# The rotary position embedding's half swap, moved from TensorE products to transfers between SBUF partitions

**Profiler page.** One profiled execution on the slowest core, in us unless ns is written; L12 is line 12 of the kernel. 1 busy time (PEld: TensorE's weight loads), 2 busy tenths in 40 slices (PEclk: granted clock), 3 DMA queues, 4 the chain that ended last, 5 costly groups with the idle time before them and its releaser, 6 DMA issues.

```text
span 3307.5 us, 46343 instructions
## 1 busy us (share of the span) xinstructions
PE 3270.7 (99%) x17122; PEld 2764.9 (84%) x17122; DVE 2292.4 (69%) x3654; ACT 1550.9 (47%) x2488; POOL 256.8 (8%) x302
## 2 busy tenths in 40 slices
PE   8999999999999999999999999999999999999999
PEld 6878888888998889878887898889887788878897
DVE  5777876568877767678755677567666886567574
ACT  4455434445544444345744444344434575444344
POOL 1000000000000000028200000000000670000000
PEclk9999999999999999999999999999999999999999
DMA  4333332333333333332222333333332232223332
GB/s 147 90 90 89 102 106 83 102 105 102 102 102 90 89 102 102 87 96 87 93 89 64 90 102 98 96 99 102 89 112 83 90 103 77 77 77 96 107 98 83
DMA packets 424926, 314.08 MB, mean 95 GB/s; under 512 B 15448, under 2 KB 421648, under 8 KB 424736
## 3 DMA queue, kind: packets, MB, share of 16 engines
q1 hardware_dynamic: 421264, 301.44, 30.5%
q0 software_dynamic: 2896, 8.49, 0.9%
q10 hardware_dynamic: 576, 1.64, 0.1%
HBM read 309.40 MB, written 2.13 MB: 94 GB/s over the span
## 4 chain that ended last, share of the span: by engine, by line
PE 90%; DVE 3%; POOL 3%; issue 2%; ACT 2%; DMA 0%; DVEq 0%; SPq 0%; ACTq 0%; POOLq 0%
PE G L828 63%; PE B L877 7%; PE G L877 6%; POOL arena L3459 2%; PE G L1094 2%; PE G L1047 1%; PE B L817 1%; PE B L711 1%; PE B L739 1%; PE G L1071 1%; PE G L762 1%; PE B L1094 1%; DVE w_lo L2462 1%; PE G L817 1%; PE G L1113 1%
## 5 line engine op out<-in xcount | busy, mean ns | idle before, releaser
L1526 ACT ACTIVATE w_hi<-raw 128x1024 fp32r<-128x1024 f32 x421 | 445.7, 1059 | 834.2 <-PE G L828 770.5
L2462 DVE TENSOR_TENSOR w_lo<-raw,w_hi 128x1024 fp32r<-128x1024 f32 x422 | 523.9, 1242 | 417.8 <-ACT w_hi L1526 409.0
L828 PE MATMUL G<-y_hi,w_hi 128*128 128x512 f32 x1824 | 719.4, 394 | 1.5 <-DVE w_lo L2462 1.4
L828 PE MATMUL G<-y_hi,w_lo 128*128 128x512 f32 x1824 | 710.3, 389 | 0.0
L828 PE MATMUL G<-y_lo,w_hi 128*128 128x512 f32 x1824 | 710.0, 389 | 0.0
L828 PE MATMUL G<-xn_hi,w_hi 128*128 128x512 f32 x1504 | 590.4, 393 | 3.5 <-DVE w_lo L2462 3.5
L828 PE MATMUL G<-xn_hi,w_lo 128*128 128x512 f32 x1504 | 585.7, 389 | 0.0
L828 PE MATMUL G<-xn_lo,w_hi 128*128 128x512 f32 x1504 | 585.4, 389 | 0.0
L828 PEld LDWEIGHTS G<-y_hi,w_hi 128*128 128x128 f32 x1824 | 342.4, 188 | 81.6 <-issue 10.0
L828 PEld LDWEIGHTS G<-y_lo,w_hi 128*128 128x128 f32 x1824 | 342.5, 188 | 73.2 <-issue 3.6
L828 PEld LDWEIGHTS G<-y_hi,w_lo 128*128 128x128 f32 x1824 | 342.4, 188 | 71.7
(11 more groups left out here) (585 smaller groups left out, 5886.0 us busy)
## 6 DMA issues: line engine op xcount, KB each, us to landing
raw<-in_w_in SPq DMA_DIRECT2D x128, 512.0 KB, 4.5
raw<-in_ffn_w_gate SPq DMA_DIRECT2D x88, 512.0 KB, 4.0
raw<-in_ffn_w_up SPq DMA_DIRECT2D x88, 512.0 KB, 5.2
raw<-in_ffn_w_down SPq DMA_DIRECT2D x64, 512.0 KB, 4.3
raw<-in_w_mlp_up SPq DMA_DIRECT2D x32, 512.0 KB, 4.5
raw<-in_w_mlp_down SPq DMA_DIRECT2D x32, 512.0 KB, 4.0
raw<-in_xa_wkv SPq DMA_DIRECT2D x32, 512.0 KB, 4.4
raw<-in_w_out SPq DMA_DIRECT2D x24, 512.0 KB, 4.0
```

The costliest lines, as they stand in the source:

```text
L828: m = pe.matmul(bank[:, 0:n], a[:, k, kt, :], b[:, kt * S:kt * S + n], start=(kt == tiles[0] and t == 0), stop=(kt == tiles[-1] and t == 2))
L1526: act.activation(weights_part(w_hi, n + 1, k), raw_part(n + 1, k), ACT.Copy).then_inc(s_whi, 1)
L2462: dve.tensor_tensor(weights_part(w_lo, n + 1, k), raw_part(n + 1, k), weights_part(w_hi, n + 1, k).bitcast(F32), ALU.subtract).then_inc(s_ ...
```

**Timings so far.**

| | before |
|---|---|
| time, median of 3 runs (lowest to highest) | 3308.68 us (3308.37 to 3308.93) |
| profiled execution: time, span | 3309.34 us, 3307.5 us |
| PE busy (TensorE products) | 3270.7 us, 99% of the span |
| DVE busy (VectorE) | 2292.4 us, 69% |
| ACT busy (ScalarE) | 1550.9 us, 47% |
| POOL busy (GpSimd) | 256.8 us, 8% |
| granted TensorE clock | 1.0 in the whole span |
| SyncE's queue q1 | 301.44 MB, its packets 30.5% of 16 engines' span |
| a weight load of 512 KB (`in_w_in`), issue to landing | 4.5 us median |
| one selection round of block 3, 128x512 (MAX8, MATCH_VALUE_LOAD, MATCH_REPLACE8) | 0.69 + 0.09 + 0.68 us |

**Reference program.**

```python
SEQ, HEAD_DIM, N_HEADS, IDX_HEADS = 512, 64, 8, 4

def apply_rope(t, cos, sin):          # t (B,S,H,d); rotate-half rotary
    half = tf.shape[-1] // 2
    t1, t2 = tf[..., :half], tf[..., half:]
    return jnp.concatenate([t1 * c - t2 * s, t2 * c + t1 * s], axis=-1)

for l in range(2):
    x = x + 0.5 * swiglu(rms_norm(x), ...)
    h = rms_norm(x)
    (a_val, a_gate, b_gate, c_gate, b_h, q, k, v, q_idx, k_idx, w_idx) = split(h @ w_in[l])
    y_a = conformer_conv(a_val, a_gate, ...)            # 31 taps
    y_b = short_gated_conv(b_gate, c_gate, b_h, ...)    # 3 taps
    q, k, q_idx, k_idx = (apply_rope(t, cos, sin) for t in (q, k, q_idx, k_idx))
    # in each block of 128 queries: score = sum over 4 indexer heads of w * relu(q_idx k_idx),
    # causal mask, top 128 keys, softmax attention over those keys alone
    y_c = dsa_attention(q, k, v, q_idx, k_idx, w_idx)
    x = x + concatenate([y_a, y_b, y_c]) @ w_out[l]
    x = x + memory_cross_attention(...)
    x = x + 0.5 * swiglu(rms_norm(x), ...)
```

**Modification.** The ten permutation products of a layer go; only the indexer key's two remain. In their place four transfers of 32x512 each, issued on the queue of the weight loads, write a tile with its 32-row halves swapped into one of four buffers; the sign of the swap goes into the sine table (`swap_sign`). The transfers of a pair's first tile are issued before the load that comes two pairs later, after waiting for that tile's evacuation; those of its second tile come after that load, when the pair is evacuated. VectorE's `rope` waits for the transfer and reads the swapped tile from SBUF instead of PSUM, and comes ahead of `index_scores`. The four buffers share their place with `v_key`, so the first evacuation of values waits for the rotation of key tile 2. The selection rounds are dealt out anew: block 2 has one round in each of panels 18 to 24; block 3 has two rounds in panel 25 and 14 in the attention steps (before: five in panels 21 to 24 and 11 in the steps).

```diff
...
@@ -263,7 +263,8 @@
         z_v, z_a = signal("s_z_vector"), signal("s_z_act")
         split_a, split_v = signal("s_split_hi"), signal("s_split_lo")
         trig_v, trig_a = signal("s_angles"), signal("s_sines")
-        rope_v = signal("s_rope")
+        rope_v, rope_a = signal("s_rope"), signal("s_rope_tile_evacuated")
+        s_swap = [sem(f"s_swapped_tile{t}") for t in range(4)]
         conv_v, conv_a, conv_p = signal("s_conv_vector"), signal("s_conv_act"), signal("s_conv_pool")
         dsa_v, dsa_a = signal("s_dsa_vector"), signal("s_dsa_act")
         kv_a = signal("s_memory_keys_act")
@@ -336,7 +337,8 @@
         v_key = [at(x * T, 512) for x in (18, 19, 20, 21)]
         w_tok = small[:, 128:144].rearrange("p (t h) -> p t h", h=4)
         rstd_tok = small[:, 240:244]
-        rope_part = at(17 * T, T)
+        rope_parts = [at(x * T, T) for x in (18, 19, 20, 17)]
+        key_rope_part = at(20 * T, T)
 
         av = [at(22 * T + k * (S + 30), S + 30) for k in range(2)]
         hc = [at(24 * T + 60 + k * (S + 2), S + 2) for k in range(2)]
@@ -427,13 +429,13 @@
         rotations |= {first_panel["q"] + 2 + t: [("q", t)] for t in range(4)} | {first_panel["k"] + 2 + t: [("k", t)] for t in range(4)}
         index_heads = {p + i: (b, (2 * i, 2 * i + 1)) for b, p in ((1, 5), (2, 10), (3, 16)) for i in range(2)}
         selections = {p: (1, range(*r)) for p, r in {6: (0, 1), 7: (1, 3), 8: (3, 7), 9: (7, 11), 10: (11, 15), 11: (15, 16)}.items()}
-        selections |= {p: (2, range(*r)) for p, r in {12: (0, 3), 13: (3, 4), 14: (4, 7), 15: (7, 10)}.items()}
-        selections |= {p: (2, range(2 * p - 26, 2 * p - 24)) for p in range(18, 21)}
-        selections |= {p: (3, range(*r)) for p, r in {21: (0, 1), 22: (1, 2), 23: (2, 3), 24: (3, 5)}.items()}
+        selections |= {p: (2, range(*r)) for p, r in {12: (0, 4), 13: (4, 6), 14: (6, 7), 15: (7, 9)}.items()}
+        selections |= {p: (2, range(p - 9, p - 8)) for p in range(18, 25)}
+        selections |= {25: (3, range(0, 2))}
         mean_step, square_step, root_step = 20, 23, 25
         short_step = 2
         kv_pause = (19, 20)
-        last_selection = {i: n for n, i in enumerate((0, 1, 3, 5, 7, 9, 11, 13, 15, 17, 19), 5)}
+        last_selection = {i: n for n, i in enumerate((-2, 0, 1, 3, 4, 5, 7, 8, 9, 11, 13, 15, 17, 19), 2)}
 
         PARTS_OF_SUM = {"norm": (0, 1), "both": (2, 3)}
 
@@ -496,6 +498,19 @@
             kind_, t = key
             return {"q": lambda: cut(qkv, t), "k": lambda: cut(qkv, 4 + t), "qi": lambda: cut(qi, t), "ki": lambda: ki}[kind_]()
 
+        swaps = [(l, key) for l in range(2) for key in [("qi", 0), ("qi", 1)] + [(x, t) for x in "qk" for t in range(4)]]
+
+        swap_at = {"qi": (1, 3), "q": range(4), "k": range(4)}
+
+        def swap_of(key):
+
+            return swap_at[key[0]][key[1]]
+
+        def swapped(l, key):
+
+            x = swap_of(key)
+            return s_swap[x], 64 * (1 + [s for s in swaps if swap_of(s[1]) == x].index((l, key)))
+
         cross_steps = [(x, b) for x in range(4) for b in range(NB)]
         head_at = {3: 0, 9: 1, 12: 2, 15: 3}
 
@@ -581,8 +596,31 @@
         def _(sp):
             load_x(sp, 0)
             load_x(sp, 1)
+
+            def swap(m, k):
+
+                for l in range(2):
+                    for name, kind in (("qidx", "qi"), ("q", "q"), ("k", "k")):
+                        i = m - P0[f"{name}{l}"]
+                        if not 0 <= i < NPAIR[f"{name}{l}"]:
+                            continue
+                        key = (kind, 2 * i + k)
+                        if k:
+                            sp.wait_ge(s_free, m + 1)
+                        else:
+                            sp.wait_ge(rope_a.sem, rope_a.at(l, *key))
+                        earlier = [x for x in swaps[:swaps.index((l, key))] if swap_of(x[1]) == swap_of(key)]
+                        if earlier:
+                            sp.wait_ge(rope_v.sem, rope_v.at("tile", earlier[-1][0], *earlier[-1][1]))
+                        x, part = rope_tile(key), rope_parts[swap_of(key)]
+                        for o in range(0, P, 32):
+                            other = o + 32 - o % 64 * 2
+                            sp.dma_start(part[o:o + 32, :], x[other:other + 32, :]).then_inc(s_swap[swap_of(key)], 16)
+
             for name in names:
                 def load(i, n, q, landed):
+                    if name[:-1] in ("conv", "k", "vv"):
+                        swap(n - 2, 0)
                     if not isinstance(n, int) or n >= 2:
 
                         sp.wait_ge(s_wlo, 2 * n - 2)
@@ -595,7 +633,9 @@
                         sp.dma_start(consts[:, P:], A["consts"][:, P:]).then_inc(s_const_more, 16)
                         for b in range(1, 4):
                             load_params(sp, b)
-                loop_pairs(sp, name, load, unroll=P0[name] < 2)
+                    if name[:-1] in ("conv", "k", "vv"):
+                        swap(n - 2, 1)
+                loop_pairs(sp, name, load, unroll=P0[name] < 2 or name[:-1] in ("conv", "k", "vv"))
             for t in range(NB):
                 if t == STORED_BY_ACT:
                     continue
@@ -1194,17 +1234,15 @@
             def rotate(l, key, among=None):
 
                 kind_, t = key
+                if kind_ != "ki":
+                    return
                 pe.wait_ge(s_free, P0[{"qi": "qidx", "ki": "kidx"}.get(kind_, kind_) + str(l)] + t // 2 + 1)
                 bank = take(("rot", l) + key, (rope_v, ("rot", l) + key), among)
-                if kind_ == "ki":
-                    twice = take(("twice", l), (rope_v, ("tile", l, "ki", 0)))
-                    pe.wait_ge(dsa_a.sem, dsa_a.at("twofold", l))
-                    pe.wait_ge(s_free, P0[f"kidx{l}"] + 1)
-                    pe.matmul(bank[:, :], twofold[:, 1, :], kw[0:64, :], start=True, stop=True)
-                    pe.matmul(twice[:, :], twofold[:, 0, :], kw[0:64, :], start=True, stop=True)\
-                      .then_inc(full.sem, full.mark("rot", l, *key))
-                    return
-                pe.matmul(bank[:, :], rot, rope_tile(key), start=True, stop=True)\
+                twice = take(("twice", l), (rope_v, ("tile", l, "ki", 0)))
+                pe.wait_ge(dsa_a.sem, dsa_a.at("twofold", l))
+                pe.wait_ge(s_free, P0[f"kidx{l}"] + 1)
+                pe.matmul(bank[:, :], twofold[:, 1, :], kw[0:64, :], start=True, stop=True)
+                pe.matmul(twice[:, :], twofold[:, 0, :], kw[0:64, :], start=True, stop=True)\
                   .then_inc(full.sem, full.mark("rot", l, *key))
 
             def values(l):
@@ -2097,9 +2135,12 @@
                             act.wait_ge(s_free, n)
                         product(n, k)
                         dst = cut(qi if name == "qidx" else qkv, 2 * i + k + (4 if name == "k" else 0))
+                        key = ({"qidx": "qi"}.get(name, name), 2 * i + k)
                         ins = act.activation(dst, G[2 * (n % 2) + k][:, :], ACT.Copy)
                         if k == 1:
                             ins.then_inc(s_free, 1)
+                        else:
+                            ins.then_inc(rope_a.sem, rope_a.mark(l, *key))
                     if p < 4:
                         for j in (2 * p, 2 * p + 1):
                             mem_hi(act, l, j)
@@ -2107,6 +2148,8 @@
                         act.wait_ge(s_free, n)
                         product(n, k)
                         act.wait_ge(rope_v.sem, rope_v.at("rstd_tok", l))
+                        if i == 0:
+                            act.wait_ge(rope_v.sem, rope_v.at("tile", l, "k", 2))
                         for b in range(NB):
                             ins = act.activation(v_key[b][:, i * 256:(i + 1) * 256],
                                                  G[2 * (n % 2) + b // 2][:, 256 * (b % 2):256 * (b % 2) + 256],
@@ -2244,13 +2287,16 @@
             dve.wait_ge(ssd_v.sem, ssd_v.at("carried", g, k))
             dve.tensor_tensor(x[:, P:S], x[:, P:S], head_carried[:, P:S], ALU.add).then_inc(ssd_v.sem, ssd_v.mark("out", g, k))
 
-        def rope(dve, link, l, key, part):
-
-            x = rope_tile(key)
-            dve.wait_ge(full.sem, full.at("rot", l, *key))
-            dve.tensor_tensor(part, B[BANK.get(("rot", l) + key, 0)][:, :], sincos_r[:, 1, :], ALU.mult)\
-               .then_inc(rope_v.sem, rope_v.mark("rot", l, *key))
-            plain = B[BANK.get(("twice", l), 0)][:, :] if key[0] == "ki" else x
+        def rope(dve, link, l, key):
+
+            x, part = rope_tile(key), key_rope_part if key[0] == "ki" else rope_parts[swap_of(key)]
+            if key[0] == "ki":
+                dve.wait_ge(full.sem, full.at("rot", l, *key))
+                plain, other = B[BANK.get(("twice", l), 0)][:, :], B[BANK.get(("rot", l) + key, 0)][:, :]
+            else:
+                dve.wait_ge(*swapped(l, key))
+                plain, other = x, part
```

(18 more changed lines are left out.)

**Estimate beforehand.** The prediction took TensorE to bound the kernel where the change acts, with VectorE just ahead. It summed 3308.7 - 19 + 3 = 3292.7 us and predicted 3292 us, between 3286 and 3303 us.

**Effect.** New time over old: 1.0019, so close to no change.

The change makes the kernel slower: 3315.02 us (16 runs, 3313.32 to 3316.55) against 3308.84 us in 16 runs of the kernel before beside it, a ratio of 1.0019 with a 95% interval of 1.0012 to 1.0026. The profiled execution took 3314.26 us, its span is 3312.5 us. The products are gone, and TensorE is busy for 3258.8 us in place of 3270.7 us, but VectorE for 2311.6 us in place of 2292.4 us.

The account below looks back on a forecast made before the run.

Parts of the forecast that it names:

- Twenty products of 0.95 us, 19 us, all on the path: Permutation products, ten a layer: removing them takes 19 us of work off TensorE, all of it on the path.
- VectorE keeps ahead, since panels 14 to 21 lose six of thirteen rounds; little waiting: Query and key panels: TensorE hurries VectorE by about 8 us a layer, but fewer selection rounds leave little waiting.
- Three rounds in the attention steps, 1.5 us a layer: Attention steps: three block 3 rounds of 1.46 us each arrive where VectorE is full; charged 1.5 us a layer.
- The delayed load is just in time: Load for panels 18 and 19, held until tile 0's evacuation: 9.3 us suffice, though only just; nothing charged.
- The rival that the prediction named: Shared queue: five delayed loads a layer each stall TensorE 2.5 us, 25 us, about 3315 us; chance of slower 0.06.

**Why the prediction was wrong.**

The main cause of the slowdown: where tiles are rotated beside GpSimd's adds, the change moved the bottleneck from TensorE to VectorE, because the rotation's first operation now reads both operands from SBUF, and there GpSimd's convolution adds slow it. The operation takes 1.29 us in place of 0.68 us, the one behind it 1.22 in place of 0.81 us and a split of weights 1.69 in place of 1.41 us, so that a panel in which a tile is rotated costs VectorE 6.5 us where its 24 products take TensorE 5.4 us. With the adds cut to 8 columns the changed kernel took 3301.6 in place of 3315.0 us (the kernel before did not move: 3308.4 us). With the adds running and only this operand read from PSUM again, which took twenty short products more, it needed 3306.2 us. A second, smaller cause are the selection rounds that now stand where the attention steps begin: with all rounds dealt out as before, 3.7 us came back with the adds running and 6.9 us with the adds cut. With both undone 3294.7 us were reached, 13.7 us below the kernel before with its adds cut.

The Trainium skill, "SBUF — State Buffer", section "Who interferes with whom", states that a VectorE instruction with two SBUF inputs contends with a GpSimd instruction that reads SBUF, and one with at most one SBUF input, outside the two-port modes, does not. These traces agree for the rotation's first operation: beside the adds 1.22 us with both operands in SBUF and 0.68 us with one in PSUM, and 0.69 us from SBUF with the adds cut. They do not show a rotation's operation slowed each time that both its operands lie in SBUF (last section).

Point by point:

- *Twenty products of 0.95 us, 19 us, all on the path.* Wrong in place and a little in size. The four for the indexer queries were not on the path: the time from panel 4 to panel 6 is 13.5 us with and without them, since the indexer's product has to wait for VectorE's rotation, for which TensorE now stands idle for 1.7 us. The other sixteen gave 7.0 us a layer where nothing hindered them (59.8 us from panel 16 to panel 25 before, 52.8 us after with the adds cut), 0.87 us each, so 14 us in all.
- *VectorE keeps ahead, since panels 14 to 21 lose six of thirteen rounds; little waiting.* This is the step that failed. The prediction counted VectorE's operations and took their durations over; it had the row with GpSimd busy for 20.00 of 20 us before it and did not ask what the change of an operand from PSUM to SBUF does beside it. From panel 16 to 25, 2.4 us a layer were left of the 7.0 us (59.8 to 57.4 us), and 0.75 us of that was given back ahead of them, where the split after panel 14 came late behind the rounds that the new dealing had brought forward into panels 12 and 13; that loss is gone both with the old dealing and with the adds cut.
- *Three rounds in the attention steps, 1.5 us a layer.* Right in kind, too small, and it charged nothing for the two rounds put into panel 25. These stand ahead of the first maxima that free the PSUM banks of the scores: TensorE waits for 2.4 us there with the adds cut and for 3.4 us with them running. Within the steps one wait of 1.1 us appeared with the adds running and 0.3 us with them cut, no more than was charged. With what follows, the time from panel 25 to the second half of the attention steps is 4.2 us longer a layer (37.9 to 42.1 us), and 2.4 us longer with the adds cut (40.3 us).
- *The delayed load is just in time.* Right. In no run does an engine wait for a load or a transfer in the mixing stage of either layer: this load was issued at 1497.94 us, the loads of that stretch landed in 5.4 us at most, and the split of its panel at 1505.54 us had waited for TensorE. The rival that the prediction named, transfers and loads in each other's way, came to the same time, 3315 us, by a cause that is not there: with every transfer in place the kernel took 3294.7 us.

Taken together for one layer: 0.7 us lost before panel 16 and 4.2 us behind panel 25, 2.4 us gained between, 2.6 us slower with the rounding. The second layer lost about as much, and the two together, some 5.2 us, cover the 4.9 us between the two profiled executions (3314.26 and 3309.34 us). The medians lie 6.2 us apart because half of the 16 runs of the kernel after took 3315.7 to 3316.6 us and the other half, the profiled one among them, 3313.3 to 3314.3 us. What makes the two groups stays open; the granted clock is 0.997 or 0.998 in the upper and 0.998 or 0.999 in the lower.

**What to carry to other kernels.**

Before work is taken off the busiest engine, look at what its consumer will read instead: an operand moved from PSUM to SBUF can nearly double the price of a VectorE operation while GpSimd works in SBUF (0.68 to 1.29 us here), and a count of operations doesn't show it. An engine that is busy for 19.4 of 20 us is a second limit a hair behind the first, so price its new operations from rows with the same operands and the same neighbours. Work that fills idle time late must not stand in the engine's order ahead of something that the next stage waits for at once.

**What the hardware showed that was not expected.**

- The contention appears as a longer instruction and not as a wait: the rotation's first operation took 0.69 us with the adds cut and 1.22 us beside them, with no idle time before it. GpSimd's adds themselves went from 0.92 us (mean, before) to 0.97 us (after).
- In the kernel before and in both runs of the changed kernel whose rotation read its first operand from PSUM again, the second operation, with both operands in SBUF directly behind one with an operand in PSUM, mostly took 0.68 us beside the adds (six, seven and seven times of eight between 1500 and 1565 us, about 1.2 us otherwise). The third, behind another with both in SBUF, took 1.1 to 1.2 us there. So putting one operand back into PSUM sped up two operations: over the ten tiles of the layer the second took 0.73 us on the mean with the products back and 1.12 us in the kernel after. Why was not tried.
- In the kernel after TensorE was busy for only 0.62 us between 1566 and 1570 us, and from 1570 to 1574 the granted clock was 0.59, so that a part of the stretch ran at the lower of its two levels, 1.2 GHz; before the change it had been 1.00 throughout. The Trainium skill, "TensorE: Matmul & The Clock Gate", section "What's actually happening", has an idle TensorE fall back to 1.2 GHz, which agrees.
